# Two-layer hybrid encoder: the mLSTM recurrence moved from a stage of its own into the last chunks of the input projection

## The chip, the core and the metric

One core of one Trainium2 chip runs the whole program. The metric is device microseconds (us) per execution. The kernel before takes 3931.49 us, the median of 3 runs (3927.02 to 3935.13).

## What is computed

The program runs two encoder layers over 2304 tokens of width 1024, a prompt of 256 and a sample of 2048. A layer normalises its rows, multiplies them with one wide weight matrix, feeds three token mixers from the columns of that product, multiplies each by a SiLU gate, and projects the joined result back. The mixer in question is A, the mLSTM: four heads of 64, two directions, chunks of 128 tokens.

```python
def step(carry, xs):                       # one chunk of one direction
    C, n, m = carry
    ...
    w_intra = jnp.exp(d_intra - m_row[..., None]) * jnp.einsum('bhld,bhsd->bhls', qc, kc)
    w_inter = jnp.exp(d_inter - m_row)
    num = (w_inter[..., None] * jnp.einsum('bhld,bhde->bhle', qc, C)
           + jnp.einsum('bhls,bhse->bhle', w_intra, vc))
    den = w_inter * jnp.einsum('bhld,bhd->bhl', qc, n) + jnp.sum(w_intra, axis=-1)
    h = num / jnp.maximum(jnp.abs(den), jnp.exp(-m_row))[..., None]
    ...
    C_new = decay[..., None, None] * C + jnp.einsum('bhsd,bhse->bhde', kw, vc)
...
h_fwd = mlstm_scan(qh, kh, vh, i_f, f_f)
h_bwd = rev(mlstm_scan(rev(qh), rev(kh), rev(vh), rev(i_b), rev(f_b)))
```

q and k come from a short convolution with SiLU; the gates i and f become running sums and maxima along the tokens. The other mixers are B, grouped-query attention, and C, a dilated window attention.

## The kernel before

A layer is four stages, one after the other, each a block that all engines leave before the next one begins: `project`, `attend_gqa`, `mlstm`, `finish`.

`project` computes the input projection transposed: 31 column tiles of 128 columns, each in 6 chunks of 384 tokens, so 186 chunks, numbered s in the order of the list `ORDER` (L191). A chunk is 24 matmuls (`chunk`, L690): 8 pieces of the contraction, three products each, since both factors are split into a high and a low part. The two accumulators (`pj_acc`) alternate; even chunks are evicted by ScalarE and odd ones by VectorE (`evict`, L836). The weight tile is loaded by SyncE's queue into one buffer (`load_weights`, L469), copied to its high part by ScalarE (`split`, L864) and to its low part by VectorE (`split`, L1066). The next tile's load waits until the low part of the tile before is done.

The loop over s is also the schedule. In slot s every engine first does its part of chunk s and then, by conditions on s, one piece of other work on earlier chunks: the dilated attention, the rotation of q and k (`ROTATED`), the convolution (`SMOOTHED`), transposes of k and v (`TURNED`), the gates from s = `GATES_AT` (147), and the head of the attention stage: its loads at `LEAD_AT` (164) and the row maxima of its first item from `MAX_AT` (169), two a slot (`maxes_beside`, L384; `max_product`, L770, on TensorE; `maximum`, L1187, on VectorE). Each engine works in order through its own list; semaphores join them. All loads and stores of the stage are issued by SyncE's one queue, in order too.

`mlstm` (L1688) walks 36 steps, 18 chunks of each direction, in six rounds of three chunks a direction. For a step SyncE loads q and k of the chunk (`ml_qk`), its k and v by token (`ml_kv`) and the broadcast gate row (`ml_mb`), the first two once for both directions (`loads`, L1759). GpSimd subtracts that row from the causal mask (`ml_arg`, L1799) and scales the keys (`ml_kw`, L1801); ScalarE takes four exponentials (L1814); TensorE makes the scores (`ml_ps_s`, L1872); VectorE multiplies both (`ml_at`, L1831). TensorE then does three products (L1881 with the state, `ml_ps_i`; L1886 for the state's update, `ml_ps_c`; L1892 within the chunk, `ml_ps_n`), and VectorE joins them, updates the state and divides (`outputs`, L1833). The result goes out through DRAM (`mh`), where `finish` reads it. Six buffers of the row, weights and results let three steps of each direction run at a time.

```python
def slots(early, late):
    early(0, 0)
    for b in range(NB):
        for u in range(NU):
            if (b, u) != (NB - 1, NU - 1):
                early(b + (u + 1) // NU, (u + 1) % NU)
            late(b, u)
```

Of the kernel before, what the change touches and what calls it, by code (L numbers as in the profile page):

```python
# [66 lines left out]
class Steps:  # L67
# [16 lines left out]
    "ml_w_ok": 2, "ml_at_ok": 2, "ml_state_ok": 2, "ml_mm_ok": 6, "ml_nd_ok": 2,  # L84
    "stored0": DMA, "stored1": DMA, **{f"ml_stored{u}{d}": DMA for u in range(3) for d in range(2)},
# [86 lines left out]
def zero_regions(k, zeros):  # L172

    def halves(planes):
        for e in range(2):
# [11 lines left out]

ROTATED = [CT_GK, CT_GQ, CT_GQ + 1, CT_GQ + 2]
# [3 lines left out]
         + ROTATED + [CT_Z + 5] + SMOOTHED + [CT_GATES, CT_MV, CT_MV + 1, CT_GV] + list(range(CT_Z + 6, CT_Z + 10)))  # L192
# [5 lines left out]
GATES_AT = 147  # L198


LEAD_AT = 164
MAX_AT = LEAD_AT + 5
# [56 lines left out]
def project(k, L, gate_cols, decay, zeros, ident, cols):  # L259
# [8 lines left out]
    NL, NX, NTR = 3, 4, 3  # L268
# [3 lines left out]
    with ExitStack() as ctx:  # L272
# [4 lines left out]
        with ExitStack() as room:  # L277
            lead = lead_buffers(k, room, "pl_")
            t_out = pair(k, room, "tt_t", [P, CHUNK // P, P])
# [7 lines left out]
        with ExitStack() as room:  # L287
# [38 lines left out]
        with ExitStack() as room:  # L326
# [4 lines left out]
        ps_o = psum(k, ctx, "dl_ps_o", [P, 512])  # L331
        ps_g = [ps_o[:, 0:4 * P].rearrange("p (i c) -> p i c", c=P), ps_v[:]]
# [7 lines left out]
                                       "row_done", "row_ok"))  # L340
        x_in = [k.sem(f"pn_x_in{u}") for u in range(NX)]
# [42 lines left out]
        def maxes_beside(s):  # L384
            return [m for m in (2 * (s - MAX_AT), 2 * (s - MAX_AT) + 1) if 0 <= m < NMAX0]

# [72 lines left out]

        def ends_of(t, d):  # L460

            return t[d][:, P - 1:P] if d == 0 else t[d][:, 0:1]
# [5 lines left out]
        def _(sp):  # L468
# [58 lines left out]
            def load_gates():  # L527
# [3 lines left out]
                past_third_room(sp)  # L531
# [75 lines left out]

            def load_lead():
                past_fourth_room(sp)
# [30 lines left out]
            for s in range(NPRE, NSLOT + 1):  # L640
# [40 lines left out]
            sp.wait_ge(g_out, (L + 1) * 8 * DMA)  # L681
            sp.wait_ge(kv_in, (L + 1) * 2 * DMA)
# [6 lines left out]
        def _(pe):  # L689
# [79 lines left out]

            def max_product(m):  # L770
                if m == 0:
                    pe.wait_ge(kv_in, (L + 1) * 2 * DMA)
                    pe.wait_ge(q_in, (L * GQ_HEADS + 1) * 3 * DMA)
                    past(pe, lnss_ok, NROT, NROT)
# [21 lines left out]
            for s in range(NPRE, NSLOT):  # L796
# [9 lines left out]
                if s == GATES_AT + 14:  # L806
                    turn_gates()
                for m in maxes_beside(s):
                    max_product(m)
                if s == MAX_AT + NMAX0 // 2 + 1:  # L810
# [50 lines left out]
        def _(act):  # L861
# [48 lines left out]
            def gate_logs():  # L910
                st = gates
                past_third_room(act)
# [72 lines left out]

            def fill_keys():
                past_fourth_room(act)
# [37 lines left out]
            for s in range(NPRE, NSLOT):  # L1025
# [13 lines left out]
                if s == GATES_AT + 14:  # L1039
                    copy_gates()  # L1040
                if s == LEAD_AT:
                    fill_keys()
                if s == MAX_AT + NMAX0 // 2 + 1:
# [19 lines left out]
        def _(dve):  # L1063
# [51 lines left out]
            def gate_sums():  # L1115
                st = gates
                past_third_room(dve)
# [60 lines left out]

            def fill_queries():
                past_fourth_room(dve)  # L1180
# [99 lines left out]
            for s in range(NPRE, NSLOT):  # L1280
# [14 lines left out]
                if s - GATES_AT in GATE_STEPS:  # L1295
                    GATE_STEPS[s - GATES_AT]()
                if s == LEAD_AT:
# [17 lines left out]
        def _(pool):  # L1315
# [5 lines left out]

            for r in range(NROT):
                sine_part(r)
    return lead
# [358 lines left out]

def mlstm(k, L, gate_cols, decay):  # L1688

    nc = k.nc
    NU = 3
    NB = NT // NU
    with ExitStack() as ctx:
        def six(name, shape):
            return [[sbuf(k, ctx, f"ml_{name}{u}{d}", shape) for d in range(2)] for u in range(NU)]


        qk = [sbuf(k, ctx, f"ml_qk{c}", [P, 6, P]) for c in range(NT)]
        kv = sbuf(k, ctx, "ml_kv", [P, NT, 2 * MH, HD + 1])
        mb = six("mb", [P, MH, P])
        h_out, at_, kw = six("h", [P, MH, HD]), six("at", [P, MH, P]), six("kw", [P, MH, HD])
        arg, w, nd, den = (pair(k, ctx, "ml_" + x, s) for x, s in (
            ("arg", [P, MH, P]), ("w", [P, MH, P]), ("nd", [P, MH, HD + 1]), ("den", [P, MH])))


        state = pair(k, ctx, "ml_state", [P, 2, 2 * (HD + 1)])
        causal = sbuf(k, ctx, "ml_causal", [P, 2, P])  # L1710
        ps_s = [psum(k, ctx, f"ml_ps_s{d}", [P, MH, P]) for d in range(2)]
        ps_i = [psum(k, ctx, f"ml_ps_i{d}", [P, 512]) for d in range(2)]
        ps_n = [psum(k, ctx, f"ml_ps_n{d}", [P, 512]) for d in range(2)]
        ps_c = [psum(k, ctx, f"ml_ps_c{d}", [P, 512]) for d in range(2)]
        loaded = [[k.sem(f"ml_loaded{u}{d}") for d in range(2)] for u in range(NU)]
        stored = [[k.sem(f"ml_stored{u}{d}") for d in range(2)] for u in range(NU)]
        const_in = k.sem("consts_in")
        fill, arg_ok, w_ok, s_ok, at_ok, kw_ok, mm_ok, chain, h_ok, state_ok, nd_ok = (
            k.sem("ml_" + s) for s in ("fill", "arg_ok", "w_ok", "s_ok", "at_ok", "kw_ok", "mm_ok", "chain",
                                       "h_ok", "state_ok", "nd_ok"))  # L1720
        block = ctx.enter_context(nc.Block())
        W = HD + 1
        NFILL = 3
        NLOAD = 3 * (NT // 2) // NU + (NT // 2) // NU

        def chunk(b, u, d):
            return b * NU + u if d == 0 else NT - 1 - (b * NU + u)

        def loaded_value(b):

            n = b + 1
            return (L * NLOAD + n + 2 * min(n, NT // 2 // NU)) * DMA

        def number(b, u, d):
            return (L * NB + b) * (2 * NU) + u * 2 + d

        def gate(which, d, c):

            t = gate_cols[:, d * 4 + which, :].rearrange("p (h c) -> p h c", c=NT)
            return t[:, :, at(c)].rearrange("p h x -> p (h x)")

        def heads(ps):
            return ps[:, 0:MH * W].rearrange("p (h e) -> p h e", e=W)

        def slots(early, late):
            early(0, 0)
            for b in range(NB):
                for u in range(NU):  # L1750
                    if (b, u) != (NB - 1, NU - 1):
                        early(b + (u + 1) // NU, (u + 1) % NU)
                    late(b, u)

        @block.sync
        def _(sp):
            sp.dma_start(causal[:], k.a["causal"]).then_inc(const_in, DMA)

            def loads(b, u):  # L1759
                for d in range(2):  # L1760
                    c, s = chunk(b, u, d), loaded[u][d]
                    tok = at(c * P, P)
                    sp.wait_ge(mm_ok, number(b, u, d) + 1)
                    if b * NU + u < NT // 2:
                        sp.dma_start(qk[c][:], k.a["mqk"][:, :, tok].rearrange("c p t -> p c t")).then_inc(s, DMA)
                        sp.dma_start(kv[:, c, :, 0:HD],
                                     k.a["tokmaj"][tok, 0:2 * MH * HD].rearrange("t (h e) -> t h e", e=HD)).then_inc(s, DMA)
                    M = k.a["gate_M"][d].rearrange("(h c) l -> c h l", c=NT)[at(c)].rearrange("c h l -> (c h) l")
                    sp.dma_start(mb[u][d][:], M.partition_broadcast(P)).then_inc(s, DMA)

            def stores(b, u):
                for d in range(2):
                    sp.wait_ge(h_ok, number(b, u, d) + 1)
                    sp.dma_start(rows_of(k.a["mh"][d], chunk(b, u, d) * P, P, 0, MH * HD),
                                 h_out[u][d][:].rearrange("p h e -> p (h e)")).then_inc(stored[u][d], DMA)

            for u in range(NU):
                loads(0, u)
            for b in range(NB - 1):
                for u in range(NU):  # L1780
                    loads(b + 1, u)
                    stores(b, u)
            for u in range(NU):
                stores(NB - 1, u)
            for u in range(NU):
                for d in range(2):
                    sp.wait_ge(stored[u][d], (L + 1) * NB * DMA + DMA)

        @block.gpsimd
        def _(pool):  # L1790
            pool.wait_ge(const_in, consts_value(L, "mlstm"))
            for b in range(NB):
                for u in range(NU):
# [560 lines left out]
```

## Time and profile before

| what | us |
|---|---|
| median of 3 runs | 3931.49 |
| the profiled execution: its own time | 3930.49 |
| its span, first to last instruction | 3928.7 |
| TensorE busy (share of the span) | 3704.9 (94%) |
| VectorE busy | 2264.6 (58%) |
| ScalarE busy | 2035.6 (52%) |
| GpSimd busy | 1238.8 (32%) |

In the first layer `project` runs to 981 us, `attend_gqa` to 1554 us, `mlstm` to 1710 us, and `finish` after it; the second layer repeats this. A row of the timeline gives the start, the duration, the engine, the line of the code, output and inputs with their shapes, and how many neighbours of one kind the row joins. SPq is SyncE's queue; PEld is TensorE's loading of weights. A matmul of 32-bit operands that are not split shows as two instructions, and durations of neighbouring matmuls overlap, so time on TensorE is read from start to start.

### The profile page before, as it was taken

The page shows a single profiled execution, that of the slowest core. Times are in us where ns is not written, and L with a number is a line of the kernel's source. Part 1 is how long each engine was busy: PE and PEld are TensorE (multiplying, and loading weights), DVE is VectorE, ACT ScalarE, POOL GpSimd, SP SyncE. Part 2 cuts the span into 40 slices and gives each one's busy share as a digit, 9 for nine tenths or more (in the row PEclk, how much of TensorE's full clock was granted, in tenths as well). Part 3 has the DMA queues.
Part 4 walks back from the last instruction along what each step waited for, and adds up shares of the span by engine and source line. Part 5 has one row for each costly group of instructions (what it writes and reads, how often), then busy time and mean ns, then how long its engine had stood idle before and what let it go on. Part 6 is the DMA issues. An engine that isn't in the chain of part 4 may idle for free. (4 is left out here: it accounts for less than half of the span.)

```text
span 3928.7 us, 56873 instructions
## 1 busy us (share of the span) xinstructions
PE 3704.9 (94%) x20128; PEld 3343.6 (85%) x20128; DVE 2264.6 (58%) x4273; ACT 2035.6 (52%) x4141; POOL 1238.8 (32%) x966
## 2 busy tenths in 40 slices
PE   8999999999999997969989999999999999979598
PEld 8999999999777875857789999999997778768577
DVE  5233335611888885867652333356128888858676
ACT  5233334721888876346452333347218888763464
POOL 0000011000677776535400000110006777765354
PEclk9999999999999998989989999999999999989899
DMA  4445355322211111745443443453222111126464
GB/s 149 139 135 160 121 162 173 99 69 80 69 36 33 33 34 49 191 134 189 146 154 122 129 143 122 142 167 100 73 80 66 33 33 33 34 59 190 133 193 140
DMA packets 467163, 427.15 MB, mean 109 GB/s; under 512 B 104160, under 2 KB 425152, under 8 KB 463808
## 3 DMA queue, kind: packets, MB, share of 16 engines
q1 hardware_dynamic: 466592, 422.48, 35.4%
q8 instruction: 160, 2.62, 0.3%
q14 instruction: 123, 1.01, 0.1%
q10 hardware_dynamic: 288, 1.05, 0.1%
HBM read 277.65 MB, written 136.32 MB: 105 GB/s over the span
## 5 line engine op out<-in xcount | busy, mean ns | idle before, releaser
L1608 POOL TENSOR_TENSOR ga_plo<-ga_prob,ga_phi 128x512 fp32r<-128x512 f32 (+1 forms) x594 | 766.1, 1301 | 973.8 <-ACT ga_prob L1550 952.3
L701 PE MATMUL pj_acc<-h_hi,pj_whi 128*128 128x384 f32 x2976 | 1029.4, 346 | 4.6 <-DVE h_lo L1082 4.6
L701 PE MATMUL pj_acc<-h_hi,pj_wlo 128*128 128x384 f32 x2976 | 999.3, 336 | 0.0
L701 PE MATMUL pj_acc<-h_lo,pj_whi 128*128 128x384 f32 x2976 | 999.0, 336 | 0.0
L1630 DVE TENSOR_REDUCE pl_mx<-ga_ps_x 128x1 f32<-128x512 f32 (+1 forms) x760 | 511.3, 679 | 143.2 <-PE ga_ps_x L1491 130.8
L701 PEld LDWEIGHTS pj_acc<-h_hi,pj_whi 128*128 128x128 f32 x2976 | 561.5, 189 | 12.2 <-DVE h_lo L1082 5.1
L701 PEld LDWEIGHTS pj_acc<-h_lo,pj_whi 128*128 128x128 f32 x2976 | 561.8, 189 | 7.1
L1548 ACT ACTIVATE ga_phi<-ga_ps_s 128x512 fp32r<-128x512 f32 (+1 forms) x792 | 469.6, 593 | 188.1 <-PE ga_ps_s L1508 181.5
L701 PEld LDWEIGHTS pj_acc<-h_hi,pj_wlo 128*128 128x128 f32 x2976 | 560.9, 188 | 0.0
L1550 ACT ACTIVATE ga_prob<-ga_ps_s 128x512 f32<-128x512 f32 (+1 forms) x792 | 465.4, 588 | 16.6 <-DVE ga_plo L1608 14.1
L1320 POOL TENSOR_TENSOR rq_sw<-rq_sw,rq_trig 128x384 f32<-128x384 f32 x48 | 52.1, 1085 | 1246.7 <-DMA rq_sw<-pj_ring 1246.7
L1072 DVE TENSOR_SCALAR pj_ring<-pj_acc 128x384 f32<-128x384 f32 (+1 forms) x164 | 95.4, 583 | 556.5 <-PE pj_acc L701 556.3
L870 ACT ACTIVATE pj_ring<-pj_acc 128x384 f32<-128x384 f32 (+2 forms) x156 | 80.1, 521 | 488.1 <-PE pj_acc L701 487.9
L1520 PE MATMUL ga_ps_o<-ga_plo,ga_vhi 128*128 128x512 f32 (+1 forms) x792 | 313.9, 396 | 17.3 <-DVE ga_plo L1608 13.6
L1517 PE MATMUL ga_ps_o<-ga_phi,ga_vhi 128*128 128x512 f32 (+1 forms) x792 | 307.2, 388 | 0.0
L1518 PE MATMUL ga_ps_o<-ga_phi,ga_vlo 128*128 128x512 f32 (+1 forms) x792 | 306.9, 387 | 0.0
L1647 DVE RECIPROCAL ga_rden<-ga_ps_o 64x64 f32<-64x64 f32 x432 | 236.1, 553 | 15.3 <-PE ga_ps_o L1520 3.4
L2188 PE MATMUL fi_ps_y<-w_out_hi,fi_mhi 128*128 128x512 f32 x576 | 233.5, 405 | 4.0 <-ACT fi_mhi L2067 4.0
L908 ACT COPY dl_pt<-dl_ps_t 128x512 f32<-128x512 f32 x108 | 63.4, 587 | 330.9 <-PE dl_ps_o L742 325.0
L2188 PE MATMUL fi_ps_y<-w_out_lo,fi_mhi 128*128 128x512 f32 x576 | 227.1, 394 | 0.0
L1520 PEld LDWEIGHTS ga_ps_o<-ga_plo,ga_vhi 128*128 128x128 f32 x792 | 148.8, 188 | 70.9 <-DVE ga_plo L1608 25.4
L1090 DVE SCALAR_TENSOR_TENSOR dl_s<-dl_dist,dl_ps_s 128x256 f32<-128x256 f32 x216 | 94.1, 477 | 184.5 <-PE dl_ps_s L717 184.5
(228 smaller groups left out, 6619.1 us busy)
## 6 DMA issues: line engine op xcount, KB each, us to landing
pj_w<-in_w_in SPq DMA_DIRECT2D x62, 512.0 KB, 3.6
dl_kv<-dil_kv SPq DMA_DIRECT2D x108, 256.0 KB, 2.9
proj<-pj_ring SPq DMA_DIRECT2D x132, 192.0 KB, 2.3
fi_z<-proj SPq DMA_DIRECT2D x36, 640.0 KB
rq_trig<-in_trig SPq DMA_DIRECT2D x48, 384.0 KB, 4.0
gqk<-rq_parts SPq DMA_DIRECT2D x48, 384.0 KB, 3.4
ml_mb<-gate_M SPq DMA_DIRECT2D x72, 256.0 KB, 4.9
y<-fi_xo SPq DMA_DIRECT2D x36, 512.0 KB, 3.2
```

The costliest lines, as they stand in the source:

```text
L701: mm = pe.matmul(acc[s % 2][:, 0:CHUNK], wt[u][:, t, :], ht[:, t, tok], start=(t == 0 and i == 0), stop=(t == KT - 1 and i == 2))
L1072: return nc.vector.tensor_scalar(out_, in_, factor, None, ALU.mult)
L1090: ins = nc.vector.scalar_tensor_tensor(out=sb_[u][:, h, :], in0=dist[i][:, 0:KW], scalar=dist[i][:, KW + h:KW + h + 1], in1=ps_s[u][:, h, ...
L1517: pe.matmul(ps_o[u][:, 0:w], v_hi[g][:, key_tile(f), :], p_hi[r][:, 0:w], start=first, stop=False)
L1518: pe.matmul(ps_o[u][:, 0:w], v_lo[g][:, key_tile(f), :], p_hi[r][:, 0:w], start=False, stop=False)
L1520: pe.matmul(ps_o[u][:, 0:w], v_hi[g][:, key_tile(f), :], p_lo[r][:, 0:w], start=False, stop=last).then_inc(pv_done, 1)
L1548: nc.scalar.activation(p_hi[r][:, 0:w], ps_s[f % 2][:, 0:w], ACT.Exp).then_inc(phi_ok, 1)
L1550: nc.scalar.activation(prob[f % 2][:, 0:w], ps_s[f % 2][:, 0:w], ACT.Exp).then_inc(exped, 1)
L1608: vector.tensor_tensor(p_lo[r][:, 0:w], prob[f % 2][:, 0:w], p_hi[r][:, 0:w].bitcast(F32), ALU.subtract).then_inc(sem, 1)
L1630: nc.vector.tensor_reduce(mx[o % 2][:, n // nk, n % nk:n % nk + 1], ps_x[m % 2][:, 0:w], AX.X, ALU.max).then_inc(max_read, 1)
L1647: divided.mark(nc.vector.reciprocal(rden[bank(o)][:, part], ps_o[bank(o)][HD:P, part]))
L2188: pe.matmul(ps_y[u][:, cols_], m_hi[u][:, t, :], w[:, t, cols_], start=(t == 0 and i == 0), stop=False)
```

## The change

The block `mlstm` goes away. Its steps, in the order forward, backward, forward and so on, run in the slots of the projection, two steps a slot, from slot `ML_AT` = 158 to 175; a step's scores, mask and exponentials come two steps ahead, so the first are in slot 157. The tiles are reordered so that the gates and the convolution are finished by then, and the head of the attention stage moves behind: loads at slot 177, maxima from 181, four a slot instead of two.

```diff
-         + ROTATED + [CT_Z + 5] + SMOOTHED + [CT_GATES, CT_MV, CT_MV + 1, CT_GV] + list(range(CT_Z + 6, CT_Z + 10)))
+         + ROTATED + [CT_GATES] + SMOOTHED + [CT_MV, CT_MV + 1, CT_GV] + list(range(CT_Z + 5, CT_Z + 10)))
-GATES_AT = 147
-LEAD_AT = 164
-MAX_AT = LEAD_AT + 5
+GATES_AT = ORDER.index(CT_GATES) * NCH + NCH + 3
+ML_AT = 158
+LEAD_AT = ML_AT + NT + 1
+MAX_AT = LEAD_AT + 4
+MAXES = 4
...
+            qk, mb = ([sbuf(k, room, f"ml_{x}{u}", z) for u in range(NML)] for x, z in (("qk", [P, 6, P]), ("mb", [P, MH, P])))
+            kw, causal = (sbuf(k, room, "ml_" + x, z) for x, z in (("kw", [P, MH, HD]), ("causal", [P, 2, P])))
+        ps_i, ps_n, ps_c = [ps_o, ps_t[0][:].rearrange("p i c -> p (i c)")], ps_v[:].rearrange("p i c -> p (i c)"), ps_t[1][:].rearrange("p i c -> p (i c)")
...
+        def ml_beside(s):
+            n = s - ML_AT
+            return [(m, m + 2) for m in (2 * n, 2 * n + 1) if -2 <= m < NSTEP]
...
+            def load_step(m):
+                (d, c), u = step(m), m % NML
...
+                past(sp, mm_ok, NSTEP, m - NML + 1)
+                sp.dma_start(qk[u][:], k.a["mqk"][:, :, row_tokens(c)].rearrange("c p t -> p c t")).then_inc(ml_loaded[u], DMA)
...
+            def store_step(m):
+                d, c = step(m)
+                past(sp, h_out_ok, NSTEP, m + 1)
...
+                for m, _ in ml_beside(s - 1):
+                    if m >= 0:
+                        store_step(m)
+                if s == ML_AT - 3:
+                    for m in range(NML):
+                        load_step(m)
+                for m, _ in ml_beside(s):
+                    if NML <= m + NML < NSTEP and m >= 0:
+                        load_step(m + NML)
...
+            def ml_products(m):
...
+                past(pe, state_ok, NSTEP, m - 1)
+                for h in range(MH):
+                    pe.matmul(ps_i[m % 2][:, h * W:(h + 1) * W], qk[u][:, h, :], state[d][:, h // 2, h % 2 * W:(h % 2 + 1) * W],
+                              start=True, stop=True)
+                past(pe, kw_ok, NSTEP, m + 1)
+                past(pe, state_ok, NSTEP, m)
...
+                past(pe, at_ok, NSTEP, m + 1)
+                past(pe, nd_ok, NSTEP, m)
...
+            def ml_outputs(m):
+                d, c = step(m)
+                st = Steps(dve, ml_chain, (L * NSTEP + m) * 4)
+                past(dve, mm_ok, NSTEP, m + 1)
+                past(dve, mh_stored[d], NT * DMA, m // 2 * DMA)
...
+            for m in range(1, NSTEP + 1):
+                if m < NSTEP:
+                    mask(m)
+                if 1 < m:
+                    weigh_keys(m - 1)
...
-                mlstm(k, L, gate_cols, decay)
```

`NML` is 3: a step's q, k, v and row sit in one of three sets of buffers, each direction loads its own, and the load of step m + 3 waits for the products of step m. The scaled keys (`ml_kw`) and the sum of the state's update (`ps_c`) have one buffer. The mask, the exponentials and the weighing of the scores are done in place, in `ml_mb`. The result leaves from `ml_nd`, a buffer for each direction, so VectorE's `ml_outputs` waits for the store of two steps before. The mLSTM's buffers take over the room of the gates, the convolution and the rotation, and the attention's first keys take over theirs; the gates no longer lie over the convolution's buffers.

TensorE, the end of a chunk late in the projection (`dl_ps_s` is the bank that the maxima borrow). Before:

```order
L701 MATMUL pj_acc<-h_hi,pj_whi 128x384
L701 MATMUL pj_acc<-h_lo,pj_whi 128x384
L701 MATMUL pj_acc<-h_hi,pj_wlo 128x384
L776 MATMUL dl_ps_s<-pl_kboth,pl_qhi 128x512 x2
L701 MATMUL pj_acc<-h_hi,pj_whi 128x384
```

The change, in a slot from 158 to 175 (`dl_ps_o`, `dl_ps_t` and `dl_ps_v` are banks of the dilated attention, used again):

```order
L778 MATMUL pj_acc<-h_hi,pj_whi 128x384
L778 MATMUL pj_acc<-h_lo,pj_whi 128x384
L778 MATMUL pj_acc<-h_hi,pj_wlo 128x384
L865 MATMUL dl_ps_o<-ml_state,ml_qk 128x65 x4
L871 MATMUL dl_ps_t<-ml_kv,ml_kw 128x130 x2
L878 MATMUL dl_ps_v<-ml_kv,ml_mb 128x65 x4
L854 MATMUL dl_ps_s<-ml_qk 128x256 x2
L865 MATMUL dl_ps_t<-ml_state,ml_qk 128x65 x4
L871 MATMUL dl_ps_t<-ml_kv,ml_kw 128x130 x2
L878 MATMUL dl_ps_v<-ml_kv,ml_mb 128x65 x4
L854 MATMUL dl_ps_s<-ml_qk 128x256 x2
L778 MATMUL pj_acc<-h_hi,pj_whi 128x384
```

Two whole steps now stand between one chunk and the next, each with the scores of the step two ahead behind its products.

TensorE in slots 181 to 184 of the change:

```order
L778 MATMUL pj_acc<-h_hi,pj_whi 128x384
L778 MATMUL pj_acc<-h_lo,pj_whi 128x384
L778 MATMUL pj_acc<-h_hi,pj_wlo 128x384
L887 MATMUL dl_ps_s<-pl_kboth,pl_qhi 128x512 x4
L778 MATMUL pj_acc<-h_hi,pj_whi 128x384
```

Four products of the maxima follow one another on two banks, where two did.

SyncE's queue around a weight load. Before, late in the projection:

```order
L505 DMA proj<-pj_ring 128x384 x2
L622 DMA pl_v<-tokmaj 128x18x64
L505 DMA proj<-pj_ring 128x384
L471 DMA pj_w<-in_w_in 128x1024
L505 DMA proj<-pj_ring 128x384 x19
```

The change, at slot 162 (slot 168 reads the same):

```order
L666 DMA ml_mb<-gate_M 128x4x128
L517 DMA pj_w<-in_w_in 128x1024
L551 DMA proj<-pj_ring 128x384
L671 DMA mh<-ml_nd 512x1x64 x2
L662 DMA ml_qk<-mqk 128x6x128
L663 DMA ml_kv<-tokmaj 128x8x64
L666 DMA ml_mb<-gate_M 128x4x128
L662 DMA ml_qk<-mqk 128x6x128
```

The stores and loads of the steps now stand behind the weight load in the queue.

## Rows read from the trace of the kernel before

**Rows 1.** The page, busy time by engine: us (share of the span) xinstructions.

```profile
PE 3704.9 (94%) x20128; PEld 3343.6 (85%) x20128; DVE 2264.6 (58%) x4273; ACT 2035.6 (52%) x4141; POOL 1238.8 (32%) x966
```

**Rows 2.** Windows: start:end, length, busy of PE, PEld, DVE, ACT, POOL, clock, DMA share, GB/s.

```profile
720.00:760.00 40.00, 40.00 (x237) 39.86 (x236) 25.86 (x48) 30.22 (x60) 0.00 (x0) 1.00 0.35 106
...
880.00:980.00 100.00, 97.93 (x562) 96.77 (x561) 19.85 (x35) 12.80 (x17) 0.00 (x0) 1.00 0.28 83
...
1640.00:1660.00 20.00, 18.70 (x145) 17.98 (x145) 19.18 (x50) 6.17 (x21) 10.06 (x11) 1.00 0.42 112
1660.00:1700.00 40.00, 34.58 (x251) 32.52 (x250) 38.53 (x100) 12.23 (x40) 16.82 (x18) 0.96 0.33 90
```

**Rows 3.** Timeline: first issues of mlstm and of finish, both layers (start, us, engine, line).

```profile
1553.77 0.33 SPq L1757 DMA_DIRECT2D ml_causal<-in_causal  x1
...
1709.58 0.37 SPq L1978 DMA_DIRECT2D fi_z<-proj  x1
...
3514.34 0.33 SPq L1757 DMA_DIRECT2D ml_causal<-in_causal  x1
...
3668.62 0.37 SPq L1978 DMA_DIRECT2D fi_z<-proj  x1
```

**Rows 4.** Timeline of TensorE in mlstm: one step cold, then two warm.

```profile
1575.83 1.81 PE L1892 MATMUL ml_ps_n<-ml_kv,ml_at 128*128 128x65 f32 x8
...
1692.16 1.97 PE L1872 MATMUL ml_ps_s<-ml_qk 128*128 128x256 f32 x8 [1.17 <-DVE ml_at L1831]
...
1693.96 1.00 PE L1881 MATMUL ml_ps_i<-ml_state,ml_qk 128*128 128x65 f32 x8
...
1694.80 0.67 PE L1886 MATMUL ml_ps_c<-ml_kv,ml_kw 128*128 128x130 f32 x4
...
1695.30 1.00 PE L1892 MATMUL ml_ps_n<-ml_kv,ml_at 128*128 128x65 f32 x8
...
1696.14 1.06 PE L1881 MATMUL ml_ps_i<-ml_state,ml_qk 128*128 128x65 f32 x8
```

**Rows 5.** Timeline of ScalarE: evictions of two even chunks late in the projection.

```profile
957.22 0.49 ACT L870 ACTIVATE pj_ring<-pj_acc 128x384 f32<-128x384 f32 x1 [7.54 <-PE pj_acc L701]
965.54 0.49 ACT L870 ACTIVATE pj_ring<-pj_acc 128x384 f32<-128x384 f32 x1 [7.83 <-PE pj_acc L701]
```

**Rows 6.** Timeline: a load's first issue, the mask that waits for it; steps 0 and 11.

```profile
1554.16 0.43 SPq L1765 DMA_DIRECT2D ml_qk<-mqk  x1
...
1560.19 1.26 POOL L1799 TENSOR_TENSOR ml_arg<-ml_causal,ml_mb 128x512 f32<-128x512 f32 x1 [14.64 <-DMA ml_mb<-gate_M]
...
1596.11 1.81 SPq L1765 DMA_DIRECT2D ml_qk<-mqk  x1
...
1603.78 1.27 POOL L1799 TENSOR_TENSOR ml_arg<-ml_causal,ml_mb 128x512 f32<-128x512 f32 x1 [1.62 <-DMA ml_mb<-gate_M]
```

**Rows 7.** Timeline: GpSimd's scaled keys; VectorE from the products to the state.

```profile
1605.00 0.62 POOL L1801 TENSOR_TENSOR ml_kw<-ml_kv,gate_cols 128x256 f32<-128x256 f32 x1
...
1702.78 0.42 DVE L1838 TENSOR_TENSOR ml_nd<-ml_ps_i,gate_cols 128x260 f32<-128x260 f32 x1
...
1703.11 0.60 DVE L1840 SCALAR_TENSOR_TENSOR ml_state<-ml_state,decay,ml_ps_c 128x130 f32<-128x130 f32 x2
```

**Rows 8.** Timeline: two products of the maxima, the next chunk, the two reductions.

```profile
920.97 0.63 PE L776 MATMUL dl_ps_s<-pl_kboth,pl_qhi 128*128 128x512 f32 x2
921.43 0.34 PE L701 MATMUL pj_acc<-h_hi,pj_whi 128*128 128x384 f32 x1
...
921.39 1.29 DVE L1189 TENSOR_REDUCE pl_mx<-dl_ps_s 128x1 f32<-128x512 f32 x2 [3.04 <-PE dl_ps_s L776]
```

**Rows 9.** Timeline: a weight's low part, the next load; then DMA issues, 1553 to 1600.

```profile
900.06 1.23 DVE L1069 TENSOR_TENSOR pj_wlo<-pj_w,pj_whi 128x1024 fp32r<-128x1024 f32 x1 [0.51 <-ACT pj_whi L867]
...
901.32 0.33 SPq L471 DMA_DIRECT2D pj_w<-in_w_in  x1
...
mh<-ml_h SPq DMA_DIRECT2D x5, 128.0 KB, 4.1
```

More of the change, by code:

```diff
@@ L83 @@
 CREDITS = {
-    "ml_w_ok": 2, "ml_at_ok": 2, "ml_state_ok": 2, "ml_mm_ok": 6, "ml_nd_ok": 2,
-    "stored0": DMA, "stored1": DMA, **{f"ml_stored{u}{d}": DMA for u in range(3) for d in range(2)},
+    "stored0": DMA, "stored1": DMA,
 }
@@ L277, in project @@
         with ExitStack() as room:
+            qk, mb = ([sbuf(k, room, f"ml_{x}{u}", z) for u in range(NML)] for x, z in (("qk", [P, 6, P]), ("mb", [P, MH, P])))
+            kw, causal = (sbuf(k, room, "ml_" + x, z) for x, z in (("kw", [P, MH, HD]), ("causal", [P, 2, P])))
+            ml_kv = [sbuf(k, room, f"ml_kv{u}", [P, 2 * MH, W]) for u in range(NML)]
+            state, nd, ml_den = (pair(k, room, "ml_" + x, z) for x, z in (
+                ("state", [P, 2, 2 * W]), ("nd", [P, MH, W]), ("den", [P, MH])))
+        with ExitStack() as room:
             lead = lead_buffers(k, room, "pl_")
+            sbuf(k, room, "pl_pad", [P, 24])
             t_out = pair(k, room, "tt_t", [P, CHUNK // P, P])
@@ L384, in maxes_beside @@
         def maxes_beside(s):
-            return [m for m in (2 * (s - MAX_AT), 2 * (s - MAX_AT) + 1) if 0 <= m < NMAX0]
+            return [m for m in range(MAXES * (s - MAX_AT), MAXES * (s - MAX_AT) + MAXES) if 0 <= m < NMAX0]
         def split_slot(pos):
@@ L458, in past_fourth_room, with past_mlstm, step, past_ml_loaded @@
             engine.wait_ge(g_turned, (L + 1) * 2)
+        def past_mlstm(engine):
+            past(engine, mm_ok, NSTEP, NSTEP)
+            for d in range(2):
+                past(engine, mh_stored[d], NT * DMA, NT * DMA)
+        def step(m):
+            return m % 2, m // 2 if m % 2 == 0 else NT - 1 - m // 2
+        def past_ml_loaded(engine, m):
+            past(engine, ml_loaded[m % NML], NSTEP // NML * 3 * DMA, (m // NML + 1) * 3 * DMA)
+        def ml_beside(s):
+            n = s - ML_AT
+            return [(m, m + 2) for m in (2 * n, 2 * n + 1) if -2 <= m < NSTEP]
+        def gate(which, d, c):
+            t = gate_cols[:, d * 4 + which, :].rearrange("p (h c) -> p h c", c=NT)
+            return t[:, :, at(c)].rearrange("p h x -> p (h x)")
+        def heads(ps):
+            return ps[:, 0:MH * W].rearrange("p (h e) -> p h e", e=W)
         def ends_of(t, d):
@@ L681, in _ @@
             sp.wait_ge(g_out, (L + 1) * 8 * DMA)
+            for d in range(2):
+                past(sp, mh_stored[d], NT * DMA, NT * DMA)
             sp.wait_ge(kv_in, (L + 1) * 2 * DMA)
@@ L984, in sigmoid, with ml_weights @@
                 nc.scalar.activation(e[v % 2][:], e[v % 2][:], ACT.Exp).then_inc(sig_ok, 1)
+            def ml_weights(m):
+                (d, c), u = step(m), m % NML
+                past(act, arg_ok, NSTEP, m + 1)
+                for h in range(MH):
+                    ins = nc.scalar.activation(mb[u][:, h, :], mb[u][:, h, :], ACT.Exp, bias=gate_cols[:, d * 4, at(c + h * NT)])
+                ins.then_inc(ml_w_ok, 1)
             def fill_keys():
-                past_fourth_room(act)
+                past_mlstm(act)
                 nc.scalar.copy(k_one[HD:P, :].rearrange("p (n t) -> p n t", t=SIDE),
@@ L1177, in gate_carries, with ml_start, weigh_scores @@
                 assert st.n == NV3, st.n
+            def ml_start():
+                past_fourth_room(dve)
+                for d in range(2):
+                    nc.vector.memset(state[d][:], 0.0).then_inc(ml_fill, 1)
+                for u in range(NML):
+                    nc.vector.memset(ml_kv[u][:, MH:, HD:W], 1.0).then_inc(ml_fill, 1)
+                past(dve, ml_fill, 2 + NML, 2 + NML)
+            def weigh_scores(m):
+                u = m % NML
+                past(dve, ml_w_ok, NSTEP, m + 1)
+                past(dve, ml_s_ok, NSTEP, m + 1)
+                nc.vector.tensor_tensor(mb[u][:], mb[u][:], ps_s[m % 2][:].rearrange("p h (x t) -> p (h x) t", t=P),
+                                        ALU.mult).then_inc(at_ok, 1)
@@ new lines, in ml_outputs @@
+            def ml_outputs(m):
[3 more added lines that the diff above has]
+                past(dve, mh_stored[d], NT * DMA, m // 2 * DMA)
+                st.mark(nc.vector.tensor_tensor(nd[d][:], heads(ps_i[m % 2]), bc_free(gate(1, d, c), W), ALU.mult))
+                for pr in range(2):
+                    ins = nc.vector.scalar_tensor_tensor(
+                        out=state[d][:, pr, :], in0=state[d][:, pr, :], scalar=decay[:, d, pr, at(c)],
+                        in1=ps_c[:, pr * 2 * W:(pr + 1) * 2 * W], op0=ALU.mult, op1=ALU.add)
+                ins.then_inc(state_ok, 1)
+                st.join()
+                nc.vector.tensor_tensor(nd[d][:], nd[d][:], heads(ps_n), ALU.add).then_inc(nd_ok, 1)
+                past(dve, nd_ok, NSTEP, m + 1)
+                dcol = nd[d][:, :, HD:W].rearrange("p h x -> p (h x)")
+                st.mark(nc.vector.scalar_tensor_tensor(out=ml_den[d][:], in0=dcol, scalar=-1.0, in1=dcol,
+                                                       op0=ALU.mult, op1=ALU.max))
+                st.join()
+                st.mark(nc.vector.tensor_tensor(ml_den[d][:], ml_den[d][:], gate(2, d, c), ALU.max))
+                st.join()
+                st.mark(nc.vector.reciprocal(ml_den[d][:], ml_den[d][:]))
+                st.join()
+                nc.vector.tensor_tensor(nd[d][:, :, 0:HD], nd[d][:, :, 0:HD], bc_free(ml_den[d][:], HD), ALU.mult).then_inc(h_out_ok, 1)
@@ L1296, in _ @@
                     GATE_STEPS[s - GATES_AT]()
+                if s == ML_AT - 3:
+                    ml_start()
+                for m, ahead in ml_beside(s):
+                    if m >= 0:
+                        ml_outputs(m)
+                    if ahead < NSTEP:
+                        weigh_scores(ahead)
                 if s == LEAD_AT:
```

255 lines of the change are left out of this document (70 added, 185 removed).

## The prediction

> **What bounds the kernel now.** I read the page first: TensorE is busy 94% of the span, every other engine at most 58% [rows 1]. Busy time by windows then tells the two places of the change apart. Late in the projection TensorE has no gap (97.93 of 100 us, the rest is the stage's end) while VectorE and ScalarE work a fifth of the time or less and GpSimd not at all [rows 2]. So there TensorE alone sets the time: two chunks take 8.32 us from eviction to eviction, 4.16 us each [rows 5], and any work on the other engines is free as long as nothing makes TensorE wait. In the mLSTM stage TensorE has gaps, 18.70 busy of 20 and 34.58 of 40 us [rows 2], because a pair of steps goes round through GpSimd, ScalarE and VectorE. The first issues of the stages bound the stage: 1553.77 to 1709.58 us in the first layer and 3514.34 to 3668.62 us in the second [rows 3].
>
> **What goes.** The stage with its entry, drain and stores: 155.8 and 154.3 us, together 310.1. What starts cold and waits for loads behind it, the start of `finish`, is still there, now behind the attention stage.
>
> **What comes to TensorE.** Its mLSTM matmuls move into a stage where it has no gap, so they cost their full length. In a warm pair of steps the starts lie at 1692.16 (scores of both, eight instructions), 1693.96, 1694.80, 1695.30 and 1696.14 us [rows 4]: scores 1.80 for two steps or 0.90 for one, 0.84 with the state, 0.50 for the update, 0.84 within the chunk, 3.08 us a step. 72 steps make 222 us. This is the main term, and with the one before it leaves 88 us to win.
>
> **The clock.** Late in the projection the granted clock is 1.00 and in the mLSTM stage, once warm, 1.00 and 0.96, with TensorE idle in 7 to 14% of the time [rows 2]; I take full clock. When the engine is cold the eight short products take 1.81 us instead of 1.00 [rows 4], so all 222 us at the lower level would cost 180 us more. The Trainium skill speaks against the change here: in "TensorE: Matmul & The Clock Gate", section "HAM oscillation — how this bites in real kernels", matmul bursts parted by waits let the clock fall, and each burst starts cold. By that rule the sum would lose the whole gain if it held in every slot; by the rows it loses nothing, and I follow the rows because the waits there were as long as those I expect here. A part of it is a rival below.
>
> **The maxima.** Two products cost a chunk 0.46 us (920.97 to 921.43), and VectorE reads both in 1.29 us, beginning 0.42 us after the first product starts [rows 8]. With four on two banks, the third waits for the first reduction and the fourth for the second: about 0.42 + 1.29 + 0.23 (half of 0.46, the fourth product), that is 1.94 us, and some 0.4 more in the odd slots, where an eviction precedes on VectorE. Four slots at 2.15 are 8.6 us against eight at 0.46, 3.7 us: 4.9 us a layer, 10 in all. The bounds are 0, if the next chunk's matmuls hid it, which the order of TensorE's list excludes, and 2 us more a layer.
>
> **The loads.** A slot holds a chunk and two steps, 4.16 + 6.16 = 10.3 us. The load of step m + 3 waits for the products of step m. From its first issue to the mask that waits for it 6.0 us went by on an idle queue and 7.7 us among other loads [rows 6]. Then come the mask, 1.27 us [rows 6], and behind it in GpSimd's order the scaled keys of step m + 2, 0.62 us [rows 7]; with these TensorE can do the update and the last product of step m + 2, 1.34 us, which closes the loop over two steps. It takes 9.2 to 10.9 us and a few hops of a semaphore, against a slot of 10.3: TensorE waits 0 to about 1 us a slot. Behind it stands a second path of nearly the same length: step m + 2's state must be written before the next step's update uses the one bank, and VectorE needs 0.93 us from the first of these instructions to the end of the state [rows 7], behind the landing of an earlier store. I take 0.4 us for each of 32 ordinary slots, 13 us.
>
> **Two slots with a weight load.** In slots 162 and 168 SyncE's queue has the next weight tile first, and that load waits for the low part of the tile before: in the trace it leaves at 901.32 us, just when a conversion of 1.23 us ends [rows 9]. Until now nothing urgent stood behind it. Now VectorE comes to that conversion only after it has weighed the scores of the slot before, which wait for a load (issued 6.4 us into that slot, so 6.0 us later 2.1 us into this one), a mask of 1.27, four exponentials (40 in 12.23 us [rows 2], so 1.2) and the weighing (a reduction as wide took 0.65 [rows 8]); with the conversion I put its end near 7 us into the slot. Behind the weight load stand the slot's stores, which land up to 4.1 us after their issue among loads [rows 9], and VectorE may not write `ml_nd` before they have landed; behind the stores stand the two loads. VectorE's outputs then begin near 11 us instead of 6.5, the state comes at 12, and TensorE, ready for the second update at 8, waits 4 us. The bounds are 0, if the conversion came at the slot's start, and 6. Four such slots make 16 us.
>
> **At no cost.** The gates now run beside the convolution, where ScalarE is busy 30.22 of 40 us and VectorE 25.86 [rows 2]; both keep a quarter free, and an eviction may come a chunk late without TensorE waiting, so I count nothing (bounds 0 and 5 us a layer). VectorE's, ScalarE's and GpSimd's steps fit into 10.3 us slots. The row of the lead in the last slot hides behind the last chunk's eviction and store.
>
> **Sum.** -310 + 222 + 10 + 13 + 16 = -49 us. The profiled execution took 3930.5 us, 1 us under the median; I predict 3882 us, about 1.2% faster.
>
> **Rivals.**
> 1. No waits: the loads land early enough and the weight slots are harmless. For it speaks that the loop's lower bound is under the slot. The sum is then -310 + 222 + 10 = -78: 3853 us.
> 2. **The loads set the slot, and the kernel is slower.** Two loads a slot, two stores and a store of the chunk share one queue, each direction now loads q, k and v for itself, and there are only three sets of buffers. If a load takes 10 us from its issue to its mask, the loop takes 13.2 us and TensorE waits 2.9 us in each of 36 slots, 104 us: -310 + 222 + 10 + 104 gives +26, 3957 us. It decides from a wait of 2.2 us a slot (78 over 36), that is a load of some 9.3 us. Against it: even among other loads the trace shows 7.7, and here the queue rests between pairs. A milder form, 1.3 us a slot, gives 3900.
> 3. **The clock falls** in the interleaved slots, as the rule named above has it. If TensorE ran a tenth of the mLSTM work cold, 18 us are added: 3900 us; at three tenths, 54 us, it is no gain: 3936. For it speaks the 0.96 in the stage, against it the dense chunk of 4.16 us in every slot.
>
> **How the numbers follow.** A measurement of this kernel can tell about 0.2%, 8 us, from no change. The forecast (3866 to 3900) gets 0.52, the first rival 0.21, the second 0.15 (half of it under 3920), the third 0.12 (three quarters of it under 3920). Faster by over 0.2% collects 0.52 + 0.21 + 0.07 + 0.08 = 0.88; within 0.2% gets 0.05 and slower 0.07 from the rest of the second and third. The range 3846 to 3922 takes in the forecast, the first rival and the mild forms of the others.
>
> **What would show it.** In the changed profile: no block between attention and `finish`; slots 158 to 175 some 10 to 11 us long with TensorE's waits in them under 1 us, except two a layer of about 4 us, where SyncE's weight load comes first; the update waiting there for `ml_state`; 2 us between chunks in the four slots of the maxima; clock 1.00. I am wrong if TensorE waits over 2 us in ordinary slots, for the scaled keys (rival 2), or if the same matmuls last longer at a lower clock (rival 3).

## The result, and the profile after

The change makes the kernel slower. On one chip the changed kernel takes 4010.4 us, the median of 4 runs (4008.56 to 4011.18), and the kernel before 3929.26 us (3923.65 to 3935.13): a ratio of 1.0203, 95% interval 1.019 to 1.0215, or 81 us more. The forecast was 3882 us with a range to 3922, so the sign and the size are wrong.

The page of the changed kernel, the busy time by engine and the granted clock in 40 slices:

```profile
PE 3752.4 (94%) x20128; PEld 3383.7 (84%) x20128; DVE 2233.6 (56%) x4277; ACT 2032.0 (51%) x4141; POOL 1241.7 (31%) x966
...
PEclk9999999998899999989989999999988999999899
```

TensorE has as many instructions as before but is busy 47 us longer [rows 1]: the same matmuls last longer. The clock row shows where: an 8 in the two slices of each layer that lie wholly in the interleaved slots (902 to 1102 us and 2906 to 3106), which had 9 before. The first issues of `finish` tell when the loss comes:

```profile
1750.22 0.38 SPq L1956 DMA_DIRECT2D fi_z<-proj  x1
...
3750.48 0.38 SPq L1956 DMA_DIRECT2D fi_z<-proj  x1
```

Against 1709.58 and 3668.62 us [rows 3] it begins 41 us later in the first layer and 82 in the second. The stage is gone, as forecast, and more than all of it has been paid back inside the projection. Its interleaved slots in windows, a layer each (columns as in [rows 2]):

```profile
867.00:1095.00 228.00, 189.91 (x1089) 181.12 (x1087) 96.14 (x283) 42.83 (x129) 56.76 (x60) 0.84 0.60 159
2830.00:3060.00 230.00, 199.86 (x1170) 191.86 (x1169) 89.53 (x255) 46.79 (x136) 55.38 (x57) 0.87 0.60 159
```

TensorE, which late in the projection had no gap at clock 1.00 [rows 2], now idles 13 to 17% of the time, and the mean granted clock is 0.84 and 0.87, so part of the time at the lower of the two levels (1.2 instead of 2.4 GHz). Which wait it is, the list of TensorE's waits says (total us, times, longest):

```profile
PE dl_ps_s L854 <- DMA ml_mb<-gate_M: 77.6, 33, 3.8
...
PE dl_ps_t L871 <- DVE ml_state L1327: 5.8, 6, 2.2
PE dl_ps_s L887 <- DVE pl_mx L1354: 5.6, 8, 0.9
```

The first row did not exist late in the projection before. It is the scores (L854), waiting for the load of their step (q, k and the row), nearly once in every slot. The forecast expected a wait for the scaled keys at the update (L871). One slot in the timeline of TensorE, from the first product of its even step to that of the next slot:

```profile
939.08 1.00 PE L865 MATMUL dl_ps_o<-ml_state,ml_qk 128*128 128x65 f32 x8
939.92 0.67 PE L871 MATMUL dl_ps_t<-ml_kv,ml_kw 128*128 128x130 f32 x4
940.42 1.00 PE L878 MATMUL dl_ps_v<-ml_kv,ml_mb 128*128 128x65 f32 x8
941.26 1.08 PE L854 MATMUL dl_ps_s<-ml_qk 128*128 128x256 f32 x4
942.18 1.00 PE L865 MATMUL dl_ps_t<-ml_state,ml_qk 128*128 128x65 f32 x8
943.02 0.67 PE L871 MATMUL dl_ps_t<-ml_kv,ml_kw 128*128 128x130 f32 x4
943.52 1.00 PE L878 MATMUL dl_ps_v<-ml_kv,ml_mb 128*128 128x65 f32 x8
946.66 2.07 PE L854 MATMUL dl_ps_s<-ml_qk 128*128 128x256 f32 x4 [2.13 <-DMA ml_mb<-gate_M]
948.17 0.88 PE L778 MATMUL pj_acc<-h_hi,pj_whi 128*128 128x384 f32 x1
...
953.30 0.89 PE L865 MATMUL dl_ps_o<-ml_state,ml_qk 128*128 128x65 f32 x7
```

SyncE's queue and GpSimd's mask in the same slot:

```profile
941.46 0.37 SPq L662 DMA_DIRECT2D ml_qk<-mqk  x1
941.86 0.55 SPq L663 DMA_DIRECT2D ml_kv<-tokmaj  x1
942.45 0.58 SPq L666 DMA_DIRECT2D ml_mb<-gate_M  x1
...
946.68 1.35 POOL L1497 TENSOR_TENSOR ml_mb<-ml_causal,ml_mb 128x512 f32<-128x512 f32 x1 [5.33 <-DMA ml_mb<-gate_M]
```

Call the slot's steps m (even) and m + 1. The products of m end at 941.26, and at once the load of step m + 3 leaves, 941.46. Its scores are the ones "two ahead" of m + 1, so in TensorE's list they come straight behind the products of m + 1, which end 3.1 us later, at 944.36. The load takes 5.2 us to its mask, no more than the 6.0 and 7.7 of [rows 6]. TensorE is held for 2.30 us from the end of the products (the profile counts 2.13 of them as idle), and in order behind the scores stands the next chunk, which needs none of this.

The second loss follows. Up to 944.36 the starts lie as in [rows 4], within 0.02 us. Behind the wait the scores last 2.07 us instead of 1.08, and the next matmul starts 1.51 us after them instead of 0.92; the chunk takes 5.13 us (948.17 to 953.30) instead of 4.16 [rows 5]. Without the wait this slot would be 6.20 us for the two steps and 4.16 for the chunk, 10.36 in all; 10.36 + 2.30 + 0.59 + 0.97 = 14.22 us, which is what it measures. From slot 158 to 175 the first layer goes from 862.45 to 1119.15 us, 15.1 a slot, the two with weight loads among them; the second from 2865.88 to 3119.16, 14.9; the forecast had 10.3 and 4 more at the weight loads.

### The profile page after: what moved, and what is told of

It is laid out like the page before. It is cut to its first block and busy times, and to the rows that moved or that the text cites. A ratio compares the mean times of both kernels' runs of the same rounds, so it can differ in the third digit from the quotient of the medians.

```text
span 4008.1 us, 56900 instructions
## 1 busy us (share of the span) xinstructions
PE 3752.4 (94%) x20128; PEld 3383.7 (84%) x20128; DVE 2233.6 (56%) x4277; ACT 2032.0 (51%) x4141; POOL 1241.7 (31%) x966
## 5 line engine op out<-in xcount | busy, mean ns | idle before, releaser
L778 PE MATMUL pj_acc<-h_hi,pj_whi 128*128 128x384 f32 x2976 | 1059.3, 356 | 2.9 <-DVE h_lo L1208 2.9
L778 PE MATMUL pj_acc<-h_lo,pj_whi 128*128 128x384 f32 x2976 | 1014.4, 341 | 0.0
L778 PE MATMUL pj_acc<-h_hi,pj_wlo 128*128 128x384 f32 x2976 | 1013.5, 341 | 0.0
L778 PEld LDWEIGHTS pj_acc<-h_hi,pj_whi 128*128 128x128 f32 x2976 | 577.3, 194 | 13.0 <-DVE h_lo L1208 3.7
L778 PEld LDWEIGHTS pj_acc<-h_lo,pj_whi 128*128 128x128 f32 x2976 | 575.7, 193 | 9.7
L778 PEld LDWEIGHTS pj_acc<-h_hi,pj_wlo 128*128 128x128 f32 x2976 | 572.5, 192 | 0.0
L1712 PE MATMUL ga_ps_o<-ga_plo,ga_vhi 128*128 128x512 f32 (+1 forms) x792 | 313.9, 396 | 17.1 <-DVE ga_plo L1800 13.5
L1497 POOL TENSOR_TENSOR ml_mb<-ml_causal,ml_mb 128x512 f32<-128x512 f32 x72 | 94.6, 1314 | 654.7 <-DMA ml_mb<-gate_M 654.7
L1106 ACT ACTIVATE ml_mb<-ml_mb,gate_cols 128x128 f32<-128x128 f32 x288 | 91.6, 390 | 330.5 <-POOL ml_mb L1497 330.5
```

Source lines behind the costliest of these rows:

```text
L778: mm = pe.matmul(acc[s % 2][:, 0:CHUNK], wt[u][:, t, :], ht[:, t, tok], start=(t == 0 and i == 0), stop=(t == KT - 1 and i == 2))
L1497: nc.gpsimd.tensor_tensor(mb[u][:], causal[:, d, :].unsqueeze(1).to_broadcast([P, MH, P]), mb[u][:], ALU.subtract).then_inc(arg_ok, 1)
L1712: pe.matmul(ps_o[u][:, 0:w], v_hi[g][:, key_tile(f), :], p_lo[r][:, 0:w], start=False, stop=last).then_inc(pv_done, 1)
```

## The experiments

Beside these versions the kernel before took 3936.72 and 3937.41 us, 7 to 8 us more than beside the change, so a difference to the change's 4010.4 us is uncertain by that much.

**Where the scores stand.** One edit in TensorE's list: the odd step's scores are made behind the next chunk.

```diff
+                if 0 <= 2 * (s - ML_AT) + 1 < NSTEP:
+                    ml_scores(2 * (s - ML_AT) + 1)
                 for m, ahead in ml_beside(s):
...
-                    if ahead < NSTEP:
+                    if ahead < NSTEP and ahead % 2 == 0:
                         ml_scores(ahead)
```

> One edit to the changed kernel: on TensorE the scores of each odd step are made after the next chunk, ahead of its products, instead of right behind the products whose end lets that step's load start. Theory A (the load of step m + 3 is issued 3 us before TensorE reaches its scores, in the same slot, and the wait also lets the clock fall): the wait of 2.4 us and the cold stretch behind it go, the slot falls from 15.1 to 10.5 to 11 us, 36 slots give back 145 to 165 us: 3845 to 3865 us. Theory B (the queue of loads is too slow, the loop over the buffers sets the slot): the wait only moves to the scaled keys or the exponentials, the slot stays over 13.5 us, over 3950 us. Theory C (the clock is low because of what the mLSTM matmuls are, not because of the wait): only the waits of 78 us can go, the clock in the slots stays under 0.9, 3925 us or more.

Measured: 3885.58 us (3883.31 to 3891.86), ratio 0.9874 (0.9858 to 0.989). Two slots of it, TensorE:

```profile
883.24 1.00 PE L865 MATMUL dl_ps_o<-ml_state,ml_qk 128*128 128x65 f32 x8
...
892.74 1.02 PE L854 MATMUL dl_ps_s<-ml_qk 128*128 128x256 f32 x4
893.60 1.00 PE L865 MATMUL dl_ps_o<-ml_state,ml_qk 128*128 128x65 f32 x8
...
903.96 0.89 PE L865 MATMUL dl_ps_o<-ml_state,ml_qk 128*128 128x65 f32 x7
```

The slot is 10.36 us, no wait for a load is left in the interleaved slots, and 125 us come back (132 against the kernel before), by moving two matmuls behind 24 others. The loads themselves are as they were. So theory B falls, since no wait moved to the keys or the exponentials, and so does theory C, since the same matmuls take their short times. The time is still 20 us above the range of theory A, which counted the four slots with a weight load like the others; they hold 29.5 us more than ordinary ones. The first, 903.96 to 922.95:

```profile
913.54 1.20 PE L871 MATMUL dl_ps_t<-ml_kv,ml_kw 128*128 128x130 f32 x4 [5.47 <-DVE ml_state L1329]
914.53 1.80 PE L878 MATMUL dl_ps_v<-ml_kv,ml_mb 128*128 128x65 f32 x8
```

**The wait filled with work.** The list of the change, with 13 needless matmuls of a chunk's size in front of the scores that wait.

```diff
                     if ahead < NSTEP:
+                        if m > 0 and m % 2:
+                            for _ in range(13):
+                                pe.matmul(ps_s[ahead % 2][:].rearrange("p h t -> p (h t)")[:, 0:CHUNK], h_hi[:, 0, 0:P],
+                                          h_hi[:, 0, 0:CHUNK], start=True, stop=True)
                         ml_scores(ahead)
```

> The changed kernel with 13 needless matmuls of 384 columns (2.25 us, into the bank that the scores then overwrite) put into TensorE's list where it waits for the odd step's load; the result is unchanged. The load still comes when it comes. Theory A: TensorE is no longer idle, the clock stays at 1.00 in the slots, the scores behind the wait take 1.0 instead of 2.1 us and the next chunk 4.2 instead of 4.6 to 5.0: 1.5 to 2 us a slot, 50 to 70 us, 3940 to 3960 us. Theory C: the clock stays low as before, and the time is 4010 us or, where the load was early, up to 30 us more. Theory B: as C.

Measured: 3965.4 us (2 runs, 3962.89 and 3967.91), ratio 1.0074 (1.0052 to 1.0096), mean clock 0.982 instead of 0.965. TensorE around the filled place:

```profile
952.23 2.51 PE L925 MATMUL dl_ps_s<-h_hi 128*128 128x384 f32 x13
954.67 1.13 PE L854 MATMUL dl_ps_s<-ml_qk 128*128 128x256 f32 x4
959.80 0.44 PE L865 MATMUL dl_ps_o<-ml_state,ml_qk 128*128 128x65 f32 x3
```

The scores last 1.13 us again, and what stands between the products and the scores is about as long as the wait was. Doing more work is 45 us quicker than waiting (52 against the kernel before), 5 us above the range of theory A and far from the 4010 of theory C. This separates the two losses: at least 45 us of the 125 are the clock, and the 80 that remain to the late scores, both timed beside the same kernel before, are the wait itself or the filling in its place.

**What the scores wait for.** They need q and k, not the broadcast row, which is issued last. Here q and k signal their own semaphore, and the order stays.

```diff
-                past_ml_loaded(pe, m)
+                past(pe, ml_qk_in[u], NSTEP // NML * DMA, (m // NML + 1) * DMA)
```

> The changed kernel with a semaphore of its own for q and k, which are issued first of the three parts of a load: the scores wait for them alone, and not for k and v by token and the gate row, which follow 1.0 us later in the queue. Theory A: the wait of 2.4 us shrinks by 1 to 1.5 us, and where it gets short the clock holds in part: 3920 to 3975 us. Theory B: the parts are served together, the wait shrinks by under 0.5 us: 3990 us or more. Theory C: 36 waits shorter by 1 to 1.5 us and nothing of the clock: 3955 to 3975 us.

Measured: 3900.05 us (2 runs), ratio 0.9908 (0.9888 to 0.9929). Waits of TensorE, and the scores in one slot:

```profile
PE dl_ps_t L872 <- DVE ml_state L1328: 16.4, 6, 4.7
...
PE dl_ps_s L855 <- DMA ml_qk<-mqk: 12.7, 29, 0.7
...
941.89 1.13 PE L855 MATMUL dl_ps_s<-ml_qk 128*128 128x256 f32 x4 [0.33 <-DMA ml_qk<-mqk]
```

29 waits remain, of 0.4 us on average, and the scores behind them last 1.13 us. 110 us come back where I expected at most 90: the waits shrank by 65 us (77.6 to 12.7), more than the 54 that I had allowed, and the lower clock, which I had left in for a part of the slots, went with them.

**The weight load, behind the steps.** The late scores, and SyncE's queue issues the weight load of slots 162 and 168 behind the slot's stores and loads.

```diff
-                    if s == load_slot(new):
+                    if s == load_slot(new) and s < ML_AT:
                         load_weights(new)
...
                         load_step(m + NML)
+                for new in range(3, NCT):
+                    if s == load_slot(new) and s >= ML_AT:
+                        load_weights(new)
```

> The late scores of e1, and besides, in the slots of the mLSTM, SyncE's queue issues the next weight tile behind the slot's stores and step loads instead of ahead of them. The prediction had 4 us for each of the four slots with a weight load: if that holds, this is 12 to 18 us faster than e1. If the store ahead of which it stands is late anyway, or TensorE's order now covers it, 0 to 5 us. If the weight tile then comes too late for its chunk, slower than e1.

Measured: 3870.31 us (3867.13 to 3871.83), ratio 0.9831 (0.9815 to 0.9848), 15.3 us under the late scores alone, inside the 12 to 18 expected. The wait for the state went from `21.1, 8, 5.5` to:

```profile
PE dl_ps_t L874 <- DVE ml_state L1332: 6.2, 8, 1.4
```

**The weight load alone.** The same second edit, without the late scores.

> The change as it was timed, with one edit: SyncE's queue issues the weight load of slots 162 and 168 behind the stores and loads of the steps instead of ahead of them; the scores of the odd step stay where the change has them. Theory A (the odd step's scores wait for their row 2.1 to 2.8 us in every slot; the weight load in the queue is a second, separate loss, and it only shows where a slot is short): the slots with a weight load last 16.7 us in the trace of the change against 14.5 for the others, so at most 4 x 2.2 = 9 us go, 4000 to 4010 us, ratio 1.017 to 1.020, and the wait for ml_mb stays near 78 us. Theory B (the stores and loads behind the weight load are what makes the rows late everywhere): the wait for ml_mb falls under 20 us and the time comes to 3890 to 3920 us.

Measured: 4011.95 us (4009.68 to 4014.14), ratio 1.0193 (1.0176 to 1.021), not to be told from the change. In the first layer slot 162 falls from 16.67 to 15.42 us, and over both layers the wait for the state falls from 5.8 to 0.5 us, but the wait for the loads rises from 77.6:

```profile
PE dl_ps_s L857 <- DMA ml_mb<-gate_M: 83.5, 34, 4.2
```

Theory B falls: the stores and loads behind the weight load are not what makes every slot late. And an edit worth 15 us behind the first one is worth next to nothing in front of it, because the other wait takes it up: in both layers the slots from 158 to 175 last 156 us longer than 17 x 10.36 each, and in the change 158.

**The maxima.** The version with both edits, with three maxima a slot from slot 180 (`MAX_AT = LEAD_AT + 3`, `MAXES = 3`).

> The version with the late scores and the late weight load, with the maxima three a slot from slot 180 instead of four a slot from 181. The prediction priced the four a slot at 10 us over both layers, 4.9 a layer, for VectorE's reductions that hold the banks. If that price is right, three a slot (reductions 3 x 0.69 = 2.1 us, beside a chunk of 4.16) give back some 5 to 9 us: 3861 to 3865 us where the version without it has 3870. If the price was too high (the trace of that version shows TensorE waiting 5.6 us in all for the reductions), 0 to 5 us come back, and it is hardly to be told from that version.

Measured: 3867.5 us (3865.81 to 3868.49), ratio 0.9823 (0.9809 to 0.9838). Beside it, the version without this edit once more:

> The version with the late scores and the late weight load once more, beside the one with three maxima a slot on the same chip: ratio 0.983 to the kernel before, as in its first run, within 0.002.

Measured: 3866.64 us (3862.81 to 3868.85), ratio 0.9821 (0.9806 to 0.9835). The two are the same. Four slots of four wait about as long as six slots of three (TensorE's waits for these reductions: 5.6 us in all, and 6.7 with three):

```profile
PE dl_ps_s L890 <- DVE pl_mx L1359: 6.7, 10, 0.9
```

The version with the late scores and the late weight load beats both kernels: 1.7 to 1.8% faster than before and, by the ratios, 3.6 to 3.7% faster than the change.

## Why the prediction was wrong

**What goes, and what comes to TensorE: right.** With the late scores an ordinary slot is 10.36 us, against 4.16 + 6.16 = 10.32 forecast, and the first product follows the scores as in [rows 4]. So the two main terms stand: the stage of 310 us is gone, and 72 steps at 3.10 us are 223 us instead of 222.

**The loads: the step that failed.** "I take 0.4 us for each of 32 ordinary slots, 13 us." I had followed a load through the mask and the scaled keys to the update one slot later, and asked only whether that loop fits into 10.3 us. It does; the late scores show it, with no wait for keys or row. But the same load has an earlier reader, its own scores, and those stand in TensorE's list in the slot in which the load is issued, 3.1 us behind the products that release it. A load of 6.0 us, my own number from [rows 6], gives 6.0 - 3.1 = 2.9 us of waiting a slot; measured are 2.30 in the slot shown and 77.6 us in 33 waits, in place of the 13 us of the sum. The order of TensorE's list that stands ahead of the prediction shows the scores behind the products. Nothing in the trace of before was missing for this; I had not asked of every reader of the load where it stands.

**The clock: the second failure, and it hangs on the first.** "I follow the rows because the waits there were as long as those I expect here." The rows were of TensorE in the mLSTM stage; the waits that came were 2.30 us, not 0.4. The term stood at nothing in the sum. Counted from start to start over the 17 slots of each layer, the scores and the chunk behind the waits last 68 us more in all than their 0.92 + 4.16 us a slot. The windows, at 0.84 and 0.87, give about the same, an estimate of 0.16 x 228 + 0.13 x 230 = 66 us, and the filled wait gives 45 back.

The rule of the Trainium skill that I had set aside ("TensorE: Matmul & The Clock Gate", section "HAM oscillation — how this bites in real kernels") agrees in kind with this trace: behind such a wait most bursts start at the lower level, scores of 2.07 us instead of 1.08. The waits of the page's example are longer than most of those here; that the shorter ones cost the clock too is shown by this trace alone. By that rule the sum would lose its whole gain if it held in every slot; the 68 us are more than the 49 forecast.

**The weight loads: right in kind, too small in size.** In the change the four slots with one last 16.67, 16.19, 16.05 and 16.06 us, only 1.4 more on average than the other thirty (14.8, between 12.65 and 17.01), since they share their delay with the wait for the loads. With that wait gone the four slots last 18.99, 16.98, 18.16 and 16.86 us, 29.5 us over 4 x 10.36, against the 16 forecast and an upper bound of 6 a slot. The mechanism is the one forecast. Here are SyncE's queue, VectorE and GpSimd's keys in the first of them, whose chunk starts at 898.85 and whose products start at 903.96:

```profile
907.38 0.34 SPq L517 DMA_DIRECT2D pj_w<-in_w_in  x1
907.82 0.38 SPq L551 DMA_DIRECT2D proj<-pj_ring  x1
908.25 1.28 SPq L671 DMA_DIRECT2D mh<-ml_nd  x2
...
905.04 2.31 DVE L1197 TENSOR_TENSOR pj_wlo<-pj_w,pj_whi 128x1024 fp32r<-128x1024 f32 x1
912.39 0.43 DVE L1327 TENSOR_TENSOR ml_nd<-dl_ps_o,gate_cols 128x260 f32<-128x260 f32 x1 [5.04 <-DMA mh<-ml_nd]
...
906.22 1.61 POOL L1506 TENSOR_TENSOR ml_kw<-ml_kv,gate_cols 128x256 f32<-128x256 f32 x1
...
898.85 0.42 PE L778 MATMUL pj_acc<-h_hi,pj_whi 128*128 128x384 f32 x1
```

The conversion ends at 907.35 and the weight load leaves; the stores follow it, and VectorE may write `ml_nd` 4.1 us after the first store's issue, the landing time of [rows 9]. The forecast counted its slot from the start of the chunk: the conversion's end at 7 us, VectorE's outputs at 11, TensorE ready for the second update at 8 and waiting 4. Counted so, the trace has 8.5, 13.5, 9.2 and 5.47 us. A part of the shift is the odd step's scores, which the late scores put ahead of the products. Most of the rest is two terms that were too short: the conversion took 2.31 us instead of 1.23, beside keys that took 1.61 instead of 0.62 [rows 7] (whether one slowed the other was not tried), and in the queue the weight load and the chunk's store took 0.9 us more before the first of the steps' stores. What I missed is that the clock falls here too: behind the wait of 5.47 us the update takes 1.20 us and the last product 1.80, where the slots before have 0.67 and 1.00.

**The maxima: too high.** 10 us forecast; in the change and in the version with both edits TensorE waits 5.6 us in all for the reductions, and with three a slot nothing is won.

**At no cost: nearly.** No wait appears for the gates beside the convolution. At the start of `finish` TensorE waits 42.0 us for ScalarE's exponentials, 38.2 before, 3.8 us that I had not counted; what causes them was not tried.

**The sum with measured terms.** Over 17 slots the two layers are 80.6 and 77.2 us longer than 17 x 10.36 = 176.1. So -310 + 222 + 6 + 158 + 4 = +80, against +81 measured. Counted from start to start, 90 of the 158 are waits (84 before the odd step's scores, 6 before the update; the list, which counts idle time alone, has 77.6 and 5.8), and 68 are the slower matmuls behind them. In its first trace the version with both edits has 3.3 and 7.2 us for the two layers in place of 158: -310 + 222 + 6 + 10 + 4 = -68, against -66 and -71 measured.

**The rivals.** The second had the right sign and the right resource, with the wrong place: it asked for a load of over 9.3 us, and 5.2 was enough. Its threshold of 2.2 us a slot was about right: with the 90 us of waits alone the sum above is +12, and the other 68 came by the third rival, which came with the second and not beside it. I had given the two together 0.27 and treated them as separate; a wait long enough for the one brought the other. The first rival, 3853 us, is what the change could reach without any wait, and 3867 to 3870 was reached.

## What to carry to other kernels

When work is woven into a dense list, take each load, find every instruction that reads it, and set the time between the instruction that releases the load and the first reader in its engine's list against the load's measured latency; a loop that closes over a whole slot says nothing about a reader in the same slot. Price a wait inside a dense stretch of TensorE at its length and, where the clock falls behind it, at the slower matmuls too (here 90 and 68 us). If such a wait can't be removed, move the waiting instruction behind independent work of its engine, and only then look at the smaller waits, since they are hidden until it is gone.

## What was not expected of the hardware

Thirteen needless matmuls in place of a wait made the kernel 45 us quicker (4010.4 to 3965.4). Waits of 0.4 us on average, 29 of them, left the scores at 1.13 us, while waits of 2.13 us brought them to 2.07.

Two waits of nearly the same length ended differently. This is the first interleaved slot of each layer in the change, the scores and one early matmul of the chunk behind them:

```profile
870.14 1.13 PE L854 MATMUL dl_ps_s<-ml_qk 128*128 128x256 f32 x4 [2.25 <-DMA ml_mb<-gate_M]
...
871.60 0.52 PE L778 MATMUL pj_acc<-h_hi,pj_wlo 128*128 128x384 f32 x1
...
2873.39 1.13 PE L854 MATMUL dl_ps_s<-ml_qk 128*128 128x256 f32 x4 [2.07 <-DMA ml_mb<-gate_M]
...
2874.71 0.33 PE L778 MATMUL pj_acc<-h_hi,pj_wlo 128*128 128x384 f32 x1
```

Behind 2.25 us the scores were still short, but the clock fell in the chunk, which took 5.91 us (granted clock 0.81 from 868 to 877). Behind 2.07 us it did not fall: the chunk took 4.35 us at 1.00 (2873 to 2879). In a later slot of the second layer a wait of 2.06 us did bring the scores to 2.08. So the length of a wait alone does not say whether the clock falls behind it, nor at which matmul.
